# A fifth pair in the gate stage, moved ahead of two blocks, with token sums one block earlier and splits at the head of a block

### What is the reference?

```python
def hybrid_layer(h, ...):                       # D_MODEL 1024, SEQ 512 + 16 meta tokens, one layer
    xn = rms_norm(h, norm1)
    q, k, v, z, b_raw, a_raw, sc_c, sc_u, sc_b, gate_a, gate_b = split_columns(xn @ w_in, PROJ_WIDTHS)
...
    o = chunk_gated_delta_rule(q, k, v, g, beta)                                   # the delta stage, 8 heads
    o = rms_norm(o, o_norm) * jax.nn.silu(z)
    y_a = o @ w_dn_out                                                             # blocks "dn"
    y_b = (sc_b * causal_depthwise_conv(sc_c * sc_u, conv_sc)) @ w_sc_out          # blocks "sc"
    mixed = jax.nn.sigmoid(gate_a) * y_a + jax.nn.sigmoid(gate_b) * y_b            # gates: blocks "ga", "gb"
    h = h + mixed @ w_o                                                            # blocks "wo"
    gt, up = jnp.split(rms_norm(h, norm2) @ w_gate_up, 2, axis=-1)
    return h + (jax.nn.silu(gt) * up) @ w_down
```

### What does the change do?

`gb` 6 and `gb` 7 are also done as a pair. The order of the blocks becomes: `gb` 0 to 3 and `sc` 0 to 3 alternating, `gb` 4, `gb` 5, `sc` 4, `sc` 5, then five pairs (`gb` 6 and 7, and the four `ga` pairs), `sc` 6, `sc` 7, `dn`, `wo`. So the pairs begin at block 68 instead of 72. The token sums are made at the end of blocks 64 to 67 instead of 65 to 68, and in block 67 the first three weight sums come ahead of the fourth token sum instead of behind it (before, the two were in different blocks). In blocks 64 to 67, `dn` and `wo` ScalarE splits the next block's weights (`split_weights`, or the first two parts of a pair, `part_high`) as the first thing in the block. The first low part of the pairs that VectorE made (product 2) goes to GpSimd, the PSUM banks of the pairs' products rotate in another order, and the fourth raw weight buffer comes into use two blocks ahead of the pairs.

```diff
--- before.py
+++ after.py
@@ -18,8 +18,11 @@
 WARM = 16
 MASKED = LEVELS.index(32)
 BLOCKS = [(kind, h) for h in range(HEADS) for kind in ("q", "k", "v", "z", "c", "u", "b")]
-BLOCKS += [(kind, m) for m in range(KT) for kind in ("gb", "sc")]
-BLOCKS += [(kind, m) for kind in ("ga", "dn", "wo") for m in range(KT)]
+BLOCKS += [(kind, m) for m in range(4) for kind in ("gb", "sc")]
+BLOCKS += [("gb", 4), ("gb", 5), ("sc", 4), ("sc", 5)]
+PAIR_GATES = [("gb", 6), ("gb", 7)] + [("ga", m) for m in range(KT)]
+BLOCKS += PAIR_GATES + [("sc", 6), ("sc", 7)]
+BLOCKS += [(kind, m) for kind in ("dn", "wo") for m in range(KT)]
 BLOCKS += [(kind, m) for m in range(FT) for kind in ("gate", "up")]
 MAIN = len(BLOCKS)
 FFN = MAIN - 2 * FT
@@ -29,11 +32,11 @@
 LAST_POOL = slice(5, 7)
 STREAM = MAIN + DOWN
 AT = {b: n for n, b in enumerate(BLOCKS)}
-GA = AT["ga", 0]
-DN = AT["dn", 0]
-GATE_PAIRS = KT // 2
+GA = AT[PAIR_GATES[0]]
+AFTER = AT["sc", 6]
+GATE_PAIRS = len(PAIR_GATES) // 2
 PAIRS = GATE_PAIRS + FT
-X_SUMS_FROM = GA - 7
+X_SUMS_FROM = GA - 4
 WIDE = ("q", "k", "v", "c", "u")
 CONV = ("q", "k", "v", "u")
 LATE = ("q", "c", "u")
@@ -62,14 +65,14 @@
 NP = len(PRODUCTS)
 EARLY_F = 12
 FIRST_FF = NP * GATE_PAIRS
-ON_POOL = [0, 1] + [NP * g + i for g in range(GATE_PAIRS) for i in (3, 6)]
+ON_POOL = [0, 1, 2, 6] + [NP * g + i for g in range(1, GATE_PAIRS) for i in (3, 6)]
 ON_POOL += [FIRST_FF + i for i in (0, 1, 2, 6)] + [NP * g + i for g in range(GATE_PAIRS + 1, PAIRS) for i in (3, 6)]
 ON_DVE = [p for p in range(NP * PAIRS) if p not in ON_POOL]
 def pair_block(g):
     return GA + 2 * g if g < GATE_PAIRS else FFN + 2 * (g - GATE_PAIRS)
 PAIR_OF = {pair_block(g) + up: (g, up) for g in range(PAIRS) for up in range(2)}
 QUARTER = T // 2
-FOUR_RAW = AT["ga", 0]
+FOUR_RAW = GA - 2
 def raw_slot(n):
     return n % 3 if n < FOUR_RAW else (n - FOUR_RAW) % 4
 def raw_loads(n):
@@ -266,6 +269,7 @@
             return w_raw[:, raw_slot(n), :] if raw_slot(n) < 3 else cst_flat
         ga_gate = [qkv[:, 0, 0:T], qkv[:, 1, 0:T], qkv[:, 2, 0:T], zs[:, 1, :], gate_b[:, :], gate_a[:, :], zs[:, 0, :],
                    egate[:, 1, :]]
+        pair_gate = [mixb[:, 6, 0:T], mixb[:, 7, 0:T]] + ga_gate
         first_tokens, last_tokens = slice(META, META + QUARTER), slice(META + QUARTER, L)
         gate_operand = {"11": tuple(t[:, 0:4, first_tokens] for t in (x_hi, x_lo)),
                         "21": tuple(t[:, 4:8, first_tokens] for t in (x_hi, x_lo)),
@@ -291,9 +295,11 @@
             return (quadrants(g) | {"s1": sums[:, 0, :], "s2": sums[:, 1, :], "s3": quadrants(g)["21"],
                                     "s4": sums[:, 0, :]})[PRODUCTS[i]]
         def part_of(p, flat_weights):
-            return flat_weights[:, 512 * (p % 4):512 * (p % 4) + 512]
+            slot = (p if p < FIRST_FF else p - FIRST_FF) % 4
+            return flat_weights[:, 512 * slot:512 * slot + 512]
         def product_out(p):
-            return bank[(1, 3, 4, 5, 0, 2)[(p if p < FIRST_FF else p - FIRST_FF) % 6]][:, 0:QUARTER]
+            at = (1, 3, 4, 2, 5, 0)[p % 6] if p < FIRST_FF else (1, 3, 4, 5, 0, 2)[(p - FIRST_FF) % 6]
+            return bank[at][:, 0:QUARTER]
         tg, sg = dbank[2], dbank[3]
         def half_of(b, k):
             return bank[b][:, QUARTER * (k % 2):QUARTER * (k % 2 + 1)]
@@ -398,8 +404,8 @@
         def wait_weights_free(engine, n, half):
             if MAIN <= n < MAIN + 2:
                 engine.wait_ge(prod_done, NP * PAIRS - 4 + 2 * (n - MAIN) + half + 1)
-            elif DN <= n < DN + 2:
-                engine.wait_ge(prod_done, FIRST_FF - 4 + 2 * (n - DN) + half + 1)
+            elif AFTER <= n < AFTER + 2:
+                engine.wait_ge(prod_done, min(FIRST_FF, FIRST_FF - 2 + 2 * (n - AFTER) + half))
             elif 2 <= n < STREAM - 1:
                 engine.wait_ge(block_done, split_number(n) - 1)
         def wait_raw_loaded(engine, n):
@@ -526,8 +532,8 @@
                 if n == GA:
                     for p in ON_POOL[2:ON_POOL.index(FIRST_FF)]:
                         part_low(p)
-                    split_weights(DN, 0)
-                    split_weights(DN, 1)
+                    split_weights(AFTER, 0)
+                    split_weights(AFTER, 1)
                 if n in PAIR_OF:
                     continue
                 weights_first = n < MAIN and BLOCKS[n][0] == "b"
@@ -620,9 +626,10 @@
                 for i in range(2):
                     act.wait_ge(xs_made, 2 * k + i + 1)
                     copy(xs_hi[:, 2 * i:2 * i + 2, k, :], halves_of(dbank[2 + i][:, :])).then_inc(xs_high, 1)
-            def gate_sigmoid(m):
-                act.wait_ge(gate_scaled, gate_number("ga", m) + 1)
-                nc.scalar.activation(ga_gate[m], ga_gate[m], ACT.Sigmoid, scale=-1.0 if m % 2 else 1.0).then_inc(ge_ready, 1)
+            def gate_sigmoid(i):
+                act.wait_ge(gate_scaled, gate_number(*PAIR_GATES[i]) + 1)
+                nc.scalar.activation(pair_gate[i], pair_gate[i], ACT.Sigmoid,
+                                     scale=-1.0 if i % 2 else 1.0).then_inc(ge_ready, 1)
             def f_split(k):
                 act.wait_ge(f_ready, k + 1)
                 if k >= EARLY_F:
@@ -868,7 +875,7 @@
                         if g < GATE_PAIRS - 1:
                             part_high(p + 7 + i)
                         elif i < 2:
-                            split_weights(DN, i)
+                            split_weights(AFTER, i)
             delta = delta_steps()
             for n in range(FFN):
                 chores = evacuate(n - 1, *BLOCKS[n - 1]) if 1 <= n and n - 1 not in PAIR_OF else iter(())
@@ -879,21 +886,20 @@
                 if n in PAIR_OF:
                     continue
                 for q in range(4):
-                    weights_first = BLOCKS[n][0] in ("c", "u", "dn") or X_SUMS_FROM <= n < GA
-                    if q in (1, 2) and weights_first and n + 1 == GA:
-                        part_high(q - 1)
-                    elif q in (1, 2) and weights_first:
+                    weights_first = BLOCKS[n][0] in ("c", "u")
+                    weights_at_once = BLOCKS[n][0] in ("dn", "wo") or X_SUMS_FROM <= n < GA
+                    if q in (1, 2) and weights_first:
                         split_weights(n + 1, q - 1)
-                    if q == 0 and BLOCKS[n][0] == "wo":
+                    if q == 0 and weights_at_once:
                         for half in range(2):
-                            if n < FFN - 1:
+                            if n + 1 not in PAIR_OF:
                                 split_weights(n + 1, half)
                             else:
-                                part_high(FIRST_FF + half)
+                                part_high((FIRST_FF if n == FFN - 1 else 0) + half)
                     if n >= DELTA_FROM:
                         next(delta, None)
                     next(chores, None)
-                    if q in (1, 2) and 5 <= n + 1 < FFN and not weights_first and BLOCKS[n][0] != "wo":
+                    if q in (1, 2) and 5 <= n + 1 < FFN and not weights_first and not weights_at_once:
                         split_weights(n + 1, q - 1)
                     if q == (0 if n > 3 else 3) and 2 <= n and BLOCKS[n - 2][0] in ("q", "k", "v"):
                         silu(*BLOCKS[n - 2])
@@ -909,9 +915,9 @@
                     decay_rows()
                 if X_SUMS_FROM <= n < X_SUMS_FROM + 4:
                     x_sums_high(n - X_SUMS_FROM)
-                if n == DN:
-                    gate_sigmoid(KT - 2)
-                    gate_sigmoid(KT - 1)
+                if n == AFTER:
+                    gate_sigmoid(2 * GATE_PAIRS - 2)
+                    gate_sigmoid(2 * GATE_PAIRS - 1)
                     act.wait_ge(prod_done, FIRST_FF)
                     act.dma_start(h1[:, :, :], h_t[:, :, META:L]).then_inc(h_again, 16)
             part_high(FIRST_FF + 2)
@@ -1255,7 +1261,7 @@
                 if kind == "sc":
                     i = gate_number("gb", m)
                     dve.wait_ge(ge_ready, i + 1)
-                    link(mult(mixb[:, m, 0:T], p[0][:, :], gates[i % 2]))
+                    link(mult(mixb[:, m, 0:T], p[0][:, :], gates[i % 2] if m < 6 else mixb[:, m, 0:T]))
                     mult(mixb[:, m, 0:T], mixb[:, m, 0:T], rs1[:, META:L]).then_inc(mixb_ready, 1)
                 if kind == "dn":
                     i = gate_number("ga", m)
@@ -1368,13 +1374,13 @@
                     dve.wait_ge(xs_high, 2 * k + i + 1)
                     nc.vector.tensor_tensor(xs_lo[:, 2 * i:2 * i + 2, k, :], halves_of(dbank[2 + i][:, :]),
                                             xs_hi[:, 2 * i:2 * i + 2, k, :].bitcast(f32), ALU.subtract).then_inc(xs_low, 1)
-            def gate_scale(m):
-                dve.wait_ge(joined, join_number(m // 2, "c21" if m % 2 else "c12"))
-                x = gate_c2 if m % 2 else halves_of(tg[:, :])
```

(27 more changed lines are left out.)

### Where does the old version spend its time?

The page is one execution under the profiler, slowest core; times in us unless marked ns, Lnnn a source line. Parts: engine busy times, 40 slices in busy tenths (PEclk is TensorE's granted clock), DMA queues, the critical chain, the costliest instruction groups (busy, mean ns, idle before and its releaser), DMA issues. The chain is left out here.

```text
span 1038.9 us, 23058 instructions
## 1 busy us (share of the span) xinstructions
PE 1023.8 (99%) x9169; PEld 927.8 (89%) x9169; DVE 692.8 (67%) x1231; ACT 501.5 (48%) x1093; POOL 471.0 (45%) x397
## 2 busy tenths in 40 slices
PE   9999999999999999999999999999999999999996
PEld 8989899999999998978878988889999999988886
DVE  6575766767675757573487923699999999972103
ACT  7735445354535453552533534555555556553322
POOL 0163636354454546363544377652223222455553
PEclk9999999999999999999999999999999999999999
DMA  6222212121222122111222352313232332332312
GB/s 231 74 76 75 77 62 75 64 89 63 74 63 90 63 78 76 63 63 63 100 81 102 123 182 102 102 62 102 103 122 102 103 116 96 122 109 88 102 61 81
DMA packets 28827, 95.63 MB, mean 92 GB/s; under 512 B 2984, under 2 KB 5288, under 8 KB 28720
## 3 DMA queue, kind: packets, MB, share of 16 engines
q1 hardware_dynamic: 27520, 91.77, 26.0%
q10 hardware_dynamic: 1200, 2.38, 0.7%
HBM read 92.03 MB, written 2.11 MB: 91 GB/s over the span
## 5 line engine op out<-in xcount | busy, mean ns | idle before, releaser
L471 POOL TENSOR_TENSOR w_lo<-w_raw,w_hi 128x512 fp32r<-128x512 f32 x190 | 263.5, 1400 | 312.5 <-ACT w_hi L579 311.8
L1544 PE MATMUL bank<-x_hi,w_hi 128*128 128x258 f32 (+3 forms) x880 | 236.0, 327 | 1.5 <-POOL w_lo L471 1.4
L1544 PE MATMUL bank<-x_hi,w_lo 128*128 128x258 f32 (+3 forms) x880 | 218.7, 308 | 0.0
L1544 PE MATMUL bank<-x_lo,w_hi 128*128 128x258 f32 (+3 forms) x880 | 216.1, 307 | 0.0
L579 ACT ACTIVATE w_hi<-w_raw 128x512 fp32r<-128x512 f32 x278 | 168.0, 622 | 99.4 <-PE bank L1544 95.9
L1544 PEld LDWEIGHTS bank<-x_hi,w_hi 128*128 128x128 f32 x880 | 143.4, 189 | 11.0 <-issue 2.2
L1544 PEld LDWEIGHTS bank<-x_hi,w_lo 128*128 128x128 f32 x880 | 144.3, 189 | 8.4
L1544 PEld LDWEIGHTS bank<-x_lo,w_hi 128*128 128x128 f32 x880 | 143.4, 189 | 6.0
L1544 PE MATMUL bank<-og_hi,w_hi 128*128 128x256 f32 (+1 forms) x416 | 124.2, 299 | 1.3 <-DVE w_lo L1338 1.0
L1544 PE MATMUL bank<-xe,w_hi 128*128 128x256 f32 (+1 forms) x602 | 123.4, 293 | 0.9 <-DVE w_lo L1338 0.6
L1544 PE MATMUL bank<-og_lo,w_hi 128*128 128x256 f32 (+1 forms) x416 | 123.4, 297 | 0.0
(11 more groups left out here) (343 smaller groups left out, 1993.2 us busy)
## 6 DMA issues: line engine op xcount, KB each, us to landing
w_raw<-w_stream SPq DMA_DIRECT2D x140, 512.0 KB, 3.5
cst<-w_stream SPq DMA_DIRECT2D x22, 512.0 KB, 3.4
h_in<-h_t SPq DMA_DIRECT2D x4, 528.0 KB, 6.9
h<-h_t ACTq DMA_DIRECT2D x1, 2048.0 KB, 10.1
h_in<-gc_dram SPq DMA_DIRECT2D x7, 264.0 KB, 3.0
out<-h SPq DMA_DIRECT2D x4, 256.0 KB, 2.9
out<-h SPq DMA_DIRECT2D x2, 384.0 KB, 2.6
cst<-consts SPq DMA_DIRECT2D x1, 512.0 KB, 8.6
```

What stands on the lines that cost most here:

```text
L471: nc.gpsimd.tensor_tensor(low_weights(n)[:, at], raw_weights(n)[:, at], high_weights(n)[:, at].bitcast(f32), ALU.subtract).then_inc(wlo_re ...
L1544: return nc.tensor.matmul(o, w, x, start=start, stop=stop)
```

### What were the times without the change?

| | |
|---|---|
| time, median of 3 | 1040.43 us (1040.33 to 1040.46) |
| the profiled execution: its own time, its span | 1040.7 us, 1038.9 us |
| PE busy | 1023.8 us (99% of the span) |
| DVE busy | 692.8 us (67%) |
| ACT busy | 501.5 us (48%) |
| POOL busy | 471.0 us (45%) |
| granted TensorE clock, mean | 0.998 |

### Did it help?

Change in run time: +0.87%.

The changed kernel took 1049.78 us (median of 4, 1048.98 to 1050.17) against 1040.45 us for the kernel before on the same chip: 9.3 us slower, ratio 1.0087, 95% interval 1.0074 to 1.0099. The profiled execution of the changed kernel was its fastest, 1048.98 us with a span of 1047.2 us, 8.3 us above the span before.

What follows compares the result with a forecast made beforehand. TensorE was taken as the bound: about 3.5 us of gains against a stall of 8 us waiting for VectorE, or 5, net +4.5 or +1.5, taken as +3. Predicted 1043.4 us, range 1040.4 to 1046.4.

Steps and rivals of the forecast that it cites:

- gap before the first pair: TensorE stall at block 68 until VectorE ends the token sums near 540 us: 8 us, or 5 with fewer collisions.
- waits in the blocks ahead of the pairs: Waits for late low parts between 515.46 and 556.49 us, 2.2 us, most of it returned by head-of-block splits.
- start of the first pair: At the pairs' start, the low part given to GpSimd should return about 0.5 us.
- five pairs and six blocks in place of four pairs and eight blocks: On TensorE, a fifth pair at 10.0 us in place of two blocks at 11.1 saves 1.1 us.
- The full count of VectorE's work: Token sums with evacuations (25 us) and weight sums (2.1) from 513.2 end near 540: an 8 us TensorE stall.
- if GpSimd collides less: Lower price of the TensorE stall, with fewer GpSimd collisions with VectorE's additions: 5 us instead of 8.
- the full price: TensorE stall before the pairs taken at 8 us; less 3.5 us of gains, net +4.5 us.
- Splits at the head of the block: ScalarE splitting weights at the head of a block should return most of 2.2 us of low-part waits.
- this was foreseen: VectorE starts token sums about a microsecond after 512.2, the last head's split standing behind two weight splits on ScalarE.
- The weight sums: On VectorE, now ahead of the last token sums, they add 2.1 us to the work before the pairs.

### Why was the prediction wrong?

The forecast was 1043.4 us, 3 us slower, with a range to 1046.4; the kernel took 1049.8. The direction and the main mechanism were right: the five gate pairs begin at block 68 and not 72, TensorE waits there for all four token sums, and VectorE, which makes them one after another from the end of the delta stage on, isn't done. In the trace TensorE stands still for 9.2 us before the first pair. That is the main cause, and it is shown: with three of the four token sums left out the changed kernel took 1037.1 us, 12.7 us less, and the kernel before only 1.9 us less (1038.9 against 1040.8). The sizes were wrong, in three terms of the sum, and for one of them, the moved splits, the sign of the whole step was wrong.

Measured over the stretch from the start of block 64, in which the delta stage ends, to the first block behind the gates (`dn` 0), where the whole difference of 8.35 us between the two profiles lies (the medians differ by 9.3; the profiled execution was the fastest of the changed kernel):

| term | forecast, us | measured, us |
|---|---|---|
| gap before the first pair, beyond the ordinary spacing | +6.5 (between +8 and +5) | +9.2 |
| waits in the blocks ahead of the pairs | most of -2.2 | -0.4 (1.7 gone, 1.35 new) |
| start of the first pair | -0.5 | +1.25 (1.92 over a full-speed pair, before 0.67) |
| five pairs and six blocks in place of four pairs and eight blocks, without waits | -1.1 | -1.7 |

The last row: before, eight blocks took 46.6 us with 1.7 of waits, and a pair at full speed 9.87; after, four blocks took 23.65 with 1.35 of waits and the last two 11.0. So 44.9 + 4 x 9.87 = 84.4 before and 22.3 + 11.0 + 5 x 9.87 = 82.6 after. The measured terms add to 9.2 - 0.4 + 1.25 - 1.7 = 8.35. Waits are counted here from the starts of the matmuls, beyond the ordinary spacing (the views of waits, which count idle time alone, have 1.4 and 0.9). The forecast's 2.2 us was too high from the start, as it took the ordinary blocks at 5.55 us where they cost 5.6.

**The stall was priced twice and booked between the two.** The full count of VectorE's work gave 8 us, and 5 was set beside it "if GpSimd collides less". The step that failed is that hope: the collisions became more. Of the eight additions with which the four token sums begin, three took 1.77 to 1.79 us before the change and the others 0.68 or 0.69; after it five took 1.75 to 1.78, two 1.07 and 1.09, and one 0.68, 2.9 us more in sum. The gap was 9.2 us. The full count had taken the token sums at their old length, with the old three collisions in it. The largest new collision comes with the earlier place itself: the first token sum now follows the last head of the delta stage at once, while GpSimd still makes low parts of weights, and its two additions took 1.77 and 1.78 us in place of 0.69 each (2.2 us). Neither the splits put back nor the weight sums behind the last token sum removed it, and no run took it away alone. But the full price would not have saved the forecast: +8 in the sum gives 1045 us, and the next steps carry most of the rest.

**Splits at the head of the block were counted as a gain and were a loss.** ScalarE's splits of the next block's weights moved to the head of the blocks, and the sum had them return most of 2.2 us. With the splits of blocks 64 to 67 alone put back where they had been, the kernel took 1045.4 us, 4.4 us less. The cause is in the orders of three engines. ScalarE ends each of these blocks with the high part of the token sum and waits for VectorE there; what is first in the next block runs only then (at 519.21 in a block that had begun at 515.5). GpSimd's two subtractions follow at once, and fall on the two additions with which VectorE begins the next token sum: 1.09 and 1.78 us, and 1.07 and 1.78, in place of 0.68 each, in the second and the third. Besides, ScalarE took the last head's high part behind two splits, so that the token sums began 1.1 us later; this was foreseen. The Trainium skill, page "SBUF — State Buffer", section "SBUF: two separate sides", says that a VectorE instruction with two SBUF inputs and a GpSimd instruction that reads SBUF hold one pair of ports in turn, and that the later one waits for the whole of the other. The trace agrees in that additions of two SBUF tiles grew from 0.68 to 1.78 us while the evacuation from PSUM at 520.08 us, under the same GpSimd subtraction, took its usual 0.68 us.

**The weight sums were priced at their own length only.** The 2.1 us forecast for the three sums of weights ahead of the last token sum were right for the sums (2.0), but put behind it they took 3.4 us off the time (1046.4 us), and 3.1 us off the gap: the low part of the first, made by GpSimd, collides with the token sum as well (1.75 us for 0.68).

**The clock was left out.** After the 9.2 us pause TensorE resumed at a granted clock of 0.50, the lower of its two levels (1.2 against 2.4 GHz), for 4.0 us; matmuls of 128x256 followed each other every 0.213 us and not 0.117, and the first pair took 11.8 us where the next took 9.87. So this pause cost more than its length, 1.9 us more, where the forecast had the first pair start 0.5 us faster than before. The Trainium skill, page "TensorE: Matmul & The Clock Gate", part 1, has the clock at one of these two levels by how busy the engine has been; the two levels are what the rows show.

**What was right.** The fifth pair in place of two blocks is a gain: with three of the token sums left out of both kernels the changed one is faster by 1.8 us (1037.1 against 1038.9), and the forecast had 1.6, 1.1 for the pair and 0.5 for the start of the first. (That start has two changes in it: the low part of product 2 went from VectorE to GpSimd, and that of product 3 came from GpSimd to VectorE in exchange.) The gain can't pay for the deadline: with the splits put back and the weight sums behind the last token sum, the kernel took 1042.0 us, still 1.1 us above the kernel before, with 1.8 us of wait for the token sums left in it. That is less than the 2.2 us that the collision in its first token sum adds.

What stays open: whether the five pairs pay once the token sums are ready in time, in a kernel that computes all of them. That would need the sums started earlier or shortened, or the low parts beside the first one moved, and wasn't tried.

### What carries over to other kernels?

When a stage is moved forward, look for what it waits for on another engine and take that engine's queue up to the new deadline, row by row, and ask at each step which neighbour will run beside it at the new place: a duration read beside other neighbours, as that of the first token sum here (4.6 us before, 6.8 after), does not carry over. "As the first thing in the block" means only the first thing in that engine's order: if the engine ended the last block waiting for someone, the work is tied to that one's end, and starts with it. And price a long pause of TensorE above its length: here the slow clock after it (1.9 us) took back about what the fifth pair had brought (1.8).

### What did the runs show of the hardware?

The lower clock did not go by the length of the pause alone. In the trace of the kernel with the splits put back and the weight sums behind the last token sum, TensorE paused for 2.0 us at the first pair, and the next matmuls ran at the lower clock; with the fourth token sum left out it paused for 1.1 us there and, twelve matmuls later, for 2.1 us. Windows from 535.35 to 539 us, the first of these kernels and then the second (span, busy PE, PEld, DVE, ACT, POOL, granted clock):

```profile
535.35:539.00 3.65, 3.25 (x14) 2.95 (x15) 3.51 (x6) 2.66 (x5) 2.31 (x2) 0.53 0.00 0
```

```profile
535.35:539.00 3.65, 1.67 (x15) 1.46 (x13) 3.51 (x6) 2.57 (x5) 2.27 (x2) 1.00 0.00 0
```

After the 2.0 us pause the clock stood at half, and after the two pauses, longer in sum, at full. The same kernel does not always get the same clock either: the mean granted clock over the whole span was 0.995 in six of ten executions of the first kernel and 0.997 or 0.998 in the other four, and in the second it was 0.997 or 0.998 in nine of ten and 0.995 in one; the kernel before, which has no such pause, had 0.997 or 0.998. What decides between the two was not looked into.
